# Splitting the decay step of a gated linear attention tile and moving its cumulative sums earlier

**Profile.** How to read it: one execution, slowest core, us unless ns; L and a number is a source line. 1 busy time by engine, 2 the same in 40 slices (tenths; PEclk the granted TensorE clock), 3 DMA queues, 4 the chain that set the end, 5 groups by cost and what they waited for, 6 DMA issues and landing times. The chain is left out here.

```text
span 2377.0 us, 39571 instructions
## 1 busy us (share of the span) xinstructions
PE 2270.9 (96%) x12602; PEld 2078.2 (87%) x12602; DVE 1698.7 (71%) x2516; ACT 1003.4 (42%) x1957; POOL 1206.0 (51%) x1251
## 2 busy tenths in 40 slices
PE   7998999999999987999999999999999988999997
PEld 6988788988879866899999998899999977999996
DVE  6567765366564665898988988676666777888886
ACT  4544463333534444444444446333333336444343
POOL 2644633214433263878778775444444454555552
PEclk9999999999999998999999999999999999999999
DMA  3643436535367556544444466544444447556552
GB/s 123 197 158 127 166 142 230 174 110 173 129 217 219 161 210 231 192 171 150 159 168 160 166 225 246 172 148 142 147 154 157 146 156 258 185 194 203 186 190 103
DMA packets 264596, 412.73 MB, mean 174 GB/s; under 512 B 14109, under 2 KB 186994, under 8 KB 264498
## 3 DMA queue, kind: packets, MB, share of 16 engines
q1 hardware_dynamic: 264497, 411.45, 51.0%
HBM read 313.24 MB, written 98.16 MB: 173 GB/s over the span
## 5 line engine op out<-in xcount | busy, mean ns | idle before, releaser
L1608 PE MATMUL ps<-xo,wq 128*128 128x384 f32 (+1 forms) x1848 | 600.6, 325 | 21.7 <-POOL wq L994 4.9
L1609 PE MATMUL ps<-xo,wq 128*128 128x384 f32 (+1 forms) x1848 | 599.2, 324 | 0.0
L1610 PE MATMUL ps<-xo,wq 128*128 128x384 f32 (+1 forms) x1848 | 599.0, 324 | 0.0
L2456 DVE TENSOR_TENSOR resid<-resid,ps 128x512 f32<-128x512 f32 (+1 forms) x728 | 477.7, 681 | 73.8 <-PE ps L1610 45.2
L994 POOL TENSOR_TENSOR wq<-wu_raw,wq 128x256 fp32r<-128x256 f32 x396 | 377.2, 975 | 106.4 <-ACT wq L1106 106.4
L1608 PEld LDWEIGHTS ps<-xo,wq 128*128 128x128 f32 x1848 | 350.8, 190 | 44.4 <-issue 18.2
L1609 PEld LDWEIGHTS ps<-xo,wq 128*128 128x128 f32 x1848 | 351.5, 190 | 20.2
L1610 PEld LDWEIGHTS ps<-xo,wq 128*128 128x128 f32 x1848 | 351.5, 190 | 0.0
L2473 DVE SCALAR_TENSOR_TENSOR up_y<-up_u,params,up_y 128x768 f32<-128x768 f32 (+1 forms) x264 | 288.3, 1092 | 50.9 <-ACT up_y L1150 31.7
L514 POOL TENSOR_TENSOR wq<-wu_raw,wq 128x256 fp32r<-128x256 f32 x174 | 145.7, 859 | 305.6 <-ACT wq L1227 305.6
L1608 PE MATMUL ps<-wd_hi,hid_hi 128*128 128x512 f32 x704 | 277.1, 394 | 11.1 <-DVE resid L2456 11.1
(11 more groups left out here) (246 smaller groups left out, 4242.8 us busy)
## 6 DMA issues: line engine op xcount, KB each, us to landing
wq<-w_ops SPq DMA_DIRECT2D x176, 512.0 KB, 4.5
wu_raw<-in_w_up_dram SPq DMA_DIRECT2D x89, 512.0 KB, 4.0
w_ops<-wq SPq DMA_DIRECT2D x88, 512.0 KB, 2.6
wq<-m_ops SPq DMA_DIRECT2D x80, 512.0 KB, 3.8
wd_raw<-in_w_down_dram SPq DMA_DIRECT2D x66, 512.0 KB, 5.3
wu_raw<-in_w_in_dram SPq DMA_DIRECT2D x40, 512.0 KB, 4.9
m_ops<-wq SPq DMA_DIRECT2D x40, 512.0 KB, 3.1
x_in<-in_x_prompt_dram SPq DMA_DIRECT2D x32, 512.0 KB, 4.7
```

Source lines behind the costliest of these rows:

```text
L1608: pe.matmul(out, lh, rh, start=(first and n == 0), stop=False, skip_group_check=skip)
L1609: pe.matmul(out, ll, rh, start=False, stop=False, skip_group_check=skip)
L1610: last = pe.matmul(out, lh, rl, start=False, stop=end, skip_group_check=skip)
L2456: last = dve.tensor_tensor(resid[0:m, t, s], resid[0:m, t, s], ps[0:m, bank, :], ALU.add)
```

**Old kernel.**

| | before |
|---|---|
| time, median of 3 runs | 2377.21 us (2373.62 to 2378.68) |
| the profiled execution: its own time, span | 2378.68 us, 2377.0 us |
| PE busy | 2270.9 us (96%) |
| PE weight load busy | 2078.2 us (87%) |
| DVE busy | 1698.7 us (71%) |
| ACT busy | 1003.4 us (42%) |
| POOL busy | 1206.0 us (51%) |
| granted TensorE clock, mean | 0.988 |

**Reference program.**

```python
b = jnp.cumsum(logg, axis=3)
b_last = b[:, :, :, -1:, :]
qt = q * jnp.exp(b)
kt = k * jnp.exp(-b)
kd = k * jnp.exp(b_last - b)
att = jnp.where(mask, jnp.einsum('nbhik,nbhjk->nbhij', qt, kt), 0.0)
o_intra = jnp.einsum('nbhij,nbhjv->nbhiv', att, v)
ds = jnp.einsum('nbhck,nbhcv->nbhkv', kd, v)
decay = jnp.exp(b_last[:, :, :, 0, :])
# scan over chunks: s <- decay * s + ds;  o = o_intra + qt @ s_start
```

**Modification.** A fourth step U is put between X and Y of each full tile that has a next tile. The cumulative sums of the next tile move from Y to U, and with them ScalarE's copy of the sums and the exponential of the keys, and VectorE's subtractions and its multiply of k_exp. The exponentials of the queries and the decay stay at Y, behind o_square, and now read the copy of the sums in SBUF in place of PSUM; their multiply on VectorE comes last. The products are spread over one more step for each such tile. No operation is added or taken away.

```diff
--- before.py
+++ after.py
@@ -399,7 +399,7 @@
                 "p_done": NP * NPAIR, "r1_read": NPAIR, "r2_read": NPAIR, "r3_read": NPAIR,
                 "c11_read": NPAIR, "c12_read": NPAIR, "c21_read": NPAIR, "c22_read": NPAIR,
                 "u_done": 2, "y_first": CJ, "conv_step": 2 * CJ, "y_done": 2, "pre": nt, "pre_b": nt,
-                "soft": 3 * nt, "lg": nt, "cum": nt, "cum_read": nt, "dist": nt, "k_end_exp": nt, "qk_exp": nt,
+                "soft": 3 * nt, "lg": nt, "cum": nt, "cum_read": nt, "dist": nt, "k_end_exp": nt, "q_exped": nt, "qk_exp": nt,
                 "att_done": nt, "att_read": nt, "turned": nt, "turned_read": nt, "d1": nt, "d2": full,
                 "state0": nt, "state1": full, "o_squared": nt, "o_mean": nt, "o_rs": 2 * nt, "gla_step": nt,
                 "gla_y": nt, "y_hi": nch * HEADS + CJ, "y_lo": nch * (HEADS - 2) + CJ, "y_lo_first": 2 * nch,
@@ -552,7 +552,9 @@
         def mix_events(b):
 
             products = [(p, i) for p in range(NPAIR) for i in range(NP)]
-            steps = [(s, t) for t in range(TILES[b]) for s in ("XYZ" if tile_cols(b, t)[1] == P else "XZ")]
+
+            steps = [(s, t) for t in range(TILES[b]) for s in ("XUYZ" if tile_cols(b, t)[1] == P else "XZ")
+                     if s != "U" or t + 1 < TILES[b]]
             out, g = [], products.index(AT_SCORES) + 1 + SCORES_TO_OUTPUTS
             for p, i in products[:g]:
                 out.append(("G", p, i))
@@ -1280,15 +1282,21 @@
                     m = tile_cols(b, t)[1]
                     b_ps = ps[:, B_GATE, 0:2 * P].rearrange("p (q c) -> p q c", q=2)
                     mix.wait(act, "cum", t + 1)
+
+                    mix.wait(act, "q_exped", t)
                     mix.wait(act, "dist", t)
+                    mix.wait(act, "att_done", t)
                     act.activation(b_cum[:, :, 0:m], b_ps[:, :, 0:m], ACT.Copy)
-
-                    act.activation(q_exp[0:HK, :, 0, 0:m], b_ps[0:HK, :, 0:m], ACT.Exp, scale=1 / TAU)
-                    act.activation(q_exp[HK:P, :, 1, 0:m], b_ps[HK:P, :, 0:m], ACT.Exp, scale=1 / TAU)
+                    mix.inc(act.activation(k_exp[:, :, 0:m], b_ps[:, :, 0:m], ACT.Exp, scale=-1 / TAU), "cum_read")
+
+                def query_exps(t):
+                    m = tile_cols(b, t)[1]
+                    mix.wait(act, "cum_read", t + 1)
                     mix.wait(act, "state0", t)
                     mix.wait(act, "state1", min(t, BTS[b] // P))
-                    act.activation(decay[:, :, 0:m // CHUNK], b_ps[:, :, CHUNK - 1:m:CHUNK], ACT.Exp, scale=1 / TAU)
-                    mix.inc(act.activation(k_exp[:, :, 0:m], b_ps[:, :, 0:m], ACT.Exp, scale=-1 / TAU), "cum_read")
+                    act.activation(q_exp[0:HK, :, 0, 0:m], b_cum[0:HK, :, 0:m], ACT.Exp, scale=1 / TAU)
+                    act.activation(decay[:, :, 0:m // CHUNK], b_cum[:, :, CHUNK - 1:m:CHUNK], ACT.Exp, scale=1 / TAU)
+                    mix.inc(act.activation(q_exp[HK:P, :, 1, 0:m], b_cum[HK:P, :, 0:m], ACT.Exp, scale=1 / TAU), "q_exped")
 
                 def k_end_exp(t):
                     m = tile_cols(b, t)[1]
@@ -1388,6 +1396,7 @@
                         continue
                     if ev[0] == "S":
                         gate_exps(0)
+                        query_exps(0)
                     if ev[0] == "C":
                         turned_copy(0)
                     t = ev[1]
@@ -1397,11 +1406,14 @@
                             log_gate(t + 1)
                         if tile_cols(b, t)[1] == CHUNK:
                             o_square(t)
+                    if ev[0] == "U":
+                        gate_exps(t + 1)
                     if ev[0] == "Y":
+                        if more:
+                            k_end_exp(t + 1)
                         o_square(t)
-                    if ev[0] == ("Y" if tile_cols(b, t)[1] == P else "X") and more:
-                        gate_exps(t + 1)
-                        k_end_exp(t + 1)
+                        if more:
+                            query_exps(t + 1)
                     if ev[0] == "Z":
                         o_rs(t)
                         if more:
@@ -1737,6 +1749,7 @@
 
                 def scores(t):
                     m = tile_cols(b, t)[1]
+                    mix.wait(pe, "cum_read", t + 1)
                     mix.wait(pe, "qk_exp", t + 1)
                     mix.wait(pe, "att_read", t)
                     for h in range(HEADS):
@@ -1807,10 +1820,10 @@
                         outputs_1(t)
                         if more:
                             gate_product(t + 1)
+                    if ev[0] == "U":
+                        gate_sums(t + 1)
                     if ev[0] == "Y":
                         outputs_2(t)
-                        if more:
-                            gate_sums(t + 1)
                     if ev[0] == "Z":
                         mean_squares(t)
                         if more:
@@ -2158,22 +2171,28 @@
 
                     mix.inc(dve.scalar_tensor_tensor(lg[0:m, :], lg[0:m, :], 0.0, soft[0:m, :], ALU.min, ALU.subtract), "lg")
 
-                def decays(t):
+                def key_decays(t):
                     c0, m = tile_cols(b, t)
                     ch = m // CHUNK
                     mix.wait(dve, "cum_read", t + 1)
+                    mix.wait(dve, "turned", t)
                     bv = b_cum[:, :, 0:m].rearrange("p q (c i) -> p q c i", c=ch)
                     for q in range(2):
                         last = dve.tensor_tensor(k_end[:, q, 0:m].rearrange("p (c i) -> p c i", c=ch), bv[:, q],
                                                  bv[:, q, :, CHUNK - 1:CHUNK].to_broadcast([P, ch, CHUNK]), ALU.subtract)
                     mix.inc(last, "dist")
+                    dve.tensor_tensor(k_exp[:, :, 0:m], k_exp[:, :, 0:m], qk[:, 2:4, c0:c0 + m], ALU.mult)
+
+                def query_decays(t):
+                    c0, m = tile_cols(b, t)
+                    mix.wait(dve, "k_end_exp", t + 1)
+                    dve.tensor_tensor(k_end[:, :, 0:m], k_end[:, :, 0:m], qk[:, 2:4, c0:c0 + m], ALU.mult)
+                    mix.wait(dve, "q_exped", t + 1)
                     for e in range(2):
                         r = slice(e * HK, (e + 1) * HK)
-                        dve.scalar_tensor_tensor(q_exp[r, :, e, 0:m], q_exp[r, :, e, 0:m], HK ** -0.5, qk[r, 0:2, c0:c0 + m],
-                                                 ALU.mult, ALU.mult)
-                    dve.tensor_tensor(k_exp[:, :, 0:m], k_exp[:, :, 0:m], qk[:, 2:4, c0:c0 + m], ALU.mult)
-                    mix.wait(dve, "k_end_exp", t + 1)
-                    mix.inc(dve.tensor_tensor(k_end[:, :, 0:m], k_end[:, :, 0:m], qk[:, 2:4, c0:c0 + m], ALU.mult), "qk_exp")
+                        last = dve.scalar_tensor_tensor(q_exp[r, :, e, 0:m], q_exp[r, :, e, 0:m], HK ** -0.5, qk[r, 0:2, c0:c0 + m],
+                                                        ALU.mult, ALU.mult)
+                    mix.inc(last, "qk_exp")
 
                 def masked_scores(t):
                     m = tile_cols(b, t)[1]
@@ -2308,7 +2327,8 @@
                     if (p, i) == (3, 6):
                         mix.wait(dve, "c11_read", 4)
                         mix.wait(dve, "c12_read", 4)
-                        decays(0)
+                        key_decays(0)
+                        query_decays(0)
 
                 for ev in mix_events(b):
                     if ev[0] == "G":
@@ -2327,10 +2347,12 @@
                         if more:
                             pre_gate(t + 1)
                             log_gate(t + 1)
+                    if ev[0] == "U":
+                        key_decays(t + 1)
                     if ev[0] == "Y":
                         next_state(t, 1)
                         if more:
-                            decays(t + 1)
+                            query_decays(t + 1)
                     if ev[0] == "Z":
                         if more:
                             masked_scores(t + 1)
```

**After the run.** The kernel now needs 0.88% more time.

The change made the kernel slower. It took 2396.84 us (median of 4 runs, 2394.77 to 2398.27) against 2375.57 us for the kernel before beside it: a ratio of 1.0088, 95% interval 1.0070 to 1.0105, so about 21 us.

A forecast was written before the change was run, and what follows sets the result against it. The prediction took TensorE to bound the mixing stages; minus 10 us of waits removed plus 11.5 us added gave about +1 us of 2377, so 2378 us, with 2369 to 2387 us as the range.

The forecast's parts named there:

- 10 of the scores' 12.2 us would go: TensorE's wait of the scores for the decayed keys: earlier sums remove most of it, 10 us, except in a block's first tile.
- the chain behind the second outputs: Query chain behind Y, now last: 3.5 us against about 3.0 us of TensorE work, adding 3.5 us over seven gaps.
- each gap of one product ahead of the sums: At U in the first two blocks: about 1.0 us wait each, 8 us, of which 2.3 were there before: 6 more.
- the shorter gap before the second outputs: The gap before the outputs gets shorter and may add 2 us by estimate.
- the slower side: VectorE, waiting at one point more per tile, delays gate chain and product readers: one-product gaps wait 1.5 us; 2386 us; slower 0.30.

**Why the prediction was wrong.**

**The outcome and its cause.** The prediction said 2378 us, no difference that matters; the kernel took 2396.84 us, 21 us more than the kernel before beside it. The loss has two halves, and each was run alone. Spreading the same 31 products of a block over one more step for each tile, with the old order of all other work, cost a ratio of 1.0045. Keeping the old spacing and only splitting the decay work cost 1.0046. Both together, which is the change, cost 1.0088. In the profiles the change made the span 20.3 us longer, of which 12.6 us are more idle time of TensorE and 7.7 us the same matmuls taking longer.

**The half that the spacing costs.** A gap is what TensorE has to work on between two steps of a tile. With four gaps in a tile, most hold one product of 2.1 us where they held two. In the old order that made the scores wait 21.1 us for the decayed keys in place of 12.2. In the changed kernel the same thinning shows ahead of the sums, which wait 11.2 us for the log gate in place of 2.3. Giving the sums of the changed kernel two products in every tile took their wait to 1.5 us and raised the scores' from 13.3 to 18.0 us, with no gain in the time that can be told from noise: the filler is a fixed amount, and a fourth gap is paid out of the other three.

**The half that the order costs.** In the kernel before, VectorE stops for ScalarE's decay work in one place of a tile: it updates the state, hands over to ScalarE for the decay factor and the exponential of the keys, and stands still until it has them, 9.2 us in 14 stops. Splitting the work in the old spacing made two such places: ahead of the state update VectorE stops at the key subtractions (10.3 us in 10 stops), and behind it for the queries' exponentials, which stand there in one step with the decay factor (8.8 us in 14 stops). ScalarE in its turn now takes the exponential of the decayed keys, which waits for VectorE's subtractions, ahead of the squares, and the mean squares wait 4.8 us for those. The waits of the scores, the sums and the mean squares add up to 22.0 us with the split alone, against 14.5 us before.

Two different edits of that run left VectorE with one place to stop and brought the waits to 15.9 us. Taking the queries' exponentials before the update, into another buffer, brought the time to 1.0002 of the kernel before; the scores' wait fell from 11.5 to 5.9 us. Moving the work on the keys behind the update, and ScalarE's exponential of the decayed keys behind the squares, brought it to 1.0009; the scores' wait stayed at 11.8 us, and the mean squares' wait went. So it is the second stop, as these rows read, and not the place of the queries' exponentials by itself; no run took away a stop and changed nothing else. The Trainium skill, page "Trainium Architecture — The Big Picture", section "Inside one NeuronCore", says that each engine has an instruction stream of its own and that they meet only through semaphores. The trace agrees: in the third tile of the changed kernel VectorE stood still for 0.63 us ahead of the query multiply, with the next readout of a product behind it in its stream.

**The step that failed: the new wait of the scores.** The prediction counted that 10 of the scores' 12.2 us would go, and that the chain behind the second outputs, 3.5 us long by its durations against about 3.0 us of work for TensorE, would put back 0.5 us in each of seven gaps, 3.5 us. Together that is 6.5 us less; measured, the scores wait 13.3 us, 1.1 us more than before. The chain was measured from the end of the second outputs, as if VectorE were free then, and in the second tile of the first block, where the scores did not wait at all. The waits stood in other tiles. In the third tile of the kernel before the second outputs end at 180.29 us, the state update begins 2.0 us later, and the scores wait 2.71 us:

```profile
179.68 0.61 PE L1778 MATMUL ps<-q_exp,gla_s 128*128 128x128 f32 x4
...
182.28 1.45 DVE L2192 SCALAR_TENSOR_TENSOR gla_s<-gla_s,decay,ps 64x128 f32<-64x128 f32 x4
184.30 0.49 DVE L2167 TENSOR_TENSOR k_end<-b_cum 128x128 f32<-128x128 f32 x2 [0.57 <-ACT k_exp L1291]
...
186.39 1.16 PE L1743 MATMUL ps<-q_exp,k_exp 128*128 128x128 f32 x8 [2.71 <-DVE k_end L2176]
```

In the same tile of the changed kernel the outputs end at 192.29 us. VectorE is then in the work on the keys that the change put ahead of the update, a readout and a 2.06 us convolution follow, and the state update begins at 195.48 us, 3.2 us late; the scores then wait 3.74 us. The work on the keys takes 1.3 us of that (191.64 to 192.92 us); without it the update would be 1.9 us late by estimate, about as before. So the change moved this work to where it makes the update later, and left a handover behind it.

**The wait of the sums.** The prediction gave each gap of one product ahead of the sums a wait of about 1.0 us, 8 us in the first two blocks. Measured there are 9.9 us in 8 waits: most are of 0.83 to 0.92 us, which is near, and one is of 3.51 us, in the first tile, where VectorE came to the gate only after a state update and four sums of weights that had waited for a load. With the third block it is 11.2 us in 9 waits. So this term was right in its mechanism and about 2 us short in its own blocks. The 2 us that the prediction added for the shorter gap before the second outputs did not show: the outputs have no wait of their own, and the mean squares wait 0.7 us.

**What was left out: longer matmuls.** The sum of the prediction had only waits in it, and put nothing for the 7.7 us by which the same matmuls took longer. In the first two blocks they are 5.0 of the 12.9 us lost. Behind the longer waits TensorE ran at its lower level, 1.2 GHz, for a while: from 144.4 to 151.2 us, behind the wait of 3.51 us, the granted clock was 0.51, and from 198.9 to 203.0 us, behind the wait of 3.74 us, it was 0.59. It was 0.51 from 178.5 to 181.9 us too, behind two shorter waits, of 0.70 and 1.85 us. In the first of these stretches the sums were followed by the second outputs after 4.87 us with one product between; in another block, at the full clock, the same step took 2.64 us. The Trainium skill, page "TensorE: Matmul & The Clock Gate", section "What's actually happening", says that the array's clock depends on how busy it has lately been. The trace agrees, with the three stretches above. How the longer matmul time divides between the clock and restarts behind a wait was not measured apart.

**What was right.** No work was added, the sums' wait grew as forecast, and the slower side was given by VectorE's delays to the chains that TensorE waits for. That case was priced at 2386 us, 11 us too low: it made only each gap of one product wait 1.5 us in place of 1.0, and had neither the scores' wait nor the longer matmuls in it.

**What to carry to other kernels.**

Where one engine's fixed stock of filler covers the waits of a chain on other engines, one more step in the chain is one more gap to fill, and every gap gets thinner: count the filler in each gap, not only the length of the chain. When a step is split, count the places where one engine hands over to another and stands still for the answer: here the split made two of one, and the loss of the order went when one was left. Put work that does not need the answer into such a stop, or take what is waited for earlier. A chain's length by its durations is a lower bound: start it where the engine really comes to it in the trace, and read it in the tiles that wait.

**What the runs showed of the hardware.**

ScalarE's two exponentials of the queries, of 64x256 values each, took 0.371 and 0.379 us (medians) from PSUM in the kernel before and 0.418 and 0.413 us from SBUF after, 0.047 and 0.034 us more. The Trainium skill, page "VectorE: DVE Perf Modes", section "The TRN2 errata — SBUF-src ops pay a fixed extra latency per instruction", gives ScalarE fixed terms of 224 cycles from SBUF and 172 from PSUM at 1.2 GHz, so a difference of 0.043 us by estimate. The trace agrees.
